# Query and key projections of the last four heads: both input halves in one product of 512 columns

**Profiler page.** One profiled execution on the slowest core, in us unless ns is written; L12 is line 12 of the kernel. 1 busy time (PEld: TensorE's weight loads), 2 busy tenths in 40 slices (PEclk: granted clock), 3 DMA queues, 4 the chain that ended last, 5 costly groups with the idle time before them and its releaser, 6 DMA issues.

```text
span 1400.5 us, 19109 instructions
## 1 busy us (share of the span) xinstructions
PE 1384.1 (99%) x6690; PEld 1147.7 (82%) x6690; DVE 1114.3 (80%) x939; ACT 941.3 (67%) x876; POOL 61.2 (4%) x79
## 2 busy tenths in 40 slices
PE   9999999999999999999999999999999999999997
PEld 8988888888877888888888888888888888888885
DVE  6776545556657888888888888888888888888897
ACT  5665443354557777777777777777777777777774
POOL 2001000000003000000000000000000000002000
PEclk9999999999999999999999999999999999999999
DMA  9945877655444999999999999999999999999993
GB/s 336 363 150 180 271 249 257 228 180 188 144 151 148 404 393 393 382 394 369 375 394 373 380 387 384 371 378 395 377 360 397 385 378 383 384 372 388 396 395 118
DMA packets 200750, 453.34 MB, mean 324 GB/s; under 512 B 7616, under 2 KB 30320, under 8 KB 200704
## 3 DMA queue, kind: packets, MB, share of 16 engines
q1 hardware_dynamic: 193280, 426.27, 83.5%
q0 software_dynamic: 7248, 26.38, 5.0%
q10 hardware_dynamic: 176, 0.07, 0.0%
HBM read 432.25 MB, written 20.45 MB: 323 GB/s over the span
## 4 chain that ended last, share of the span: by engine, by line
PE 81%; issue 16%; DVE 1%; ACT 1%; POOL 1%; DMA 0%; POOLq 0%; DVEq 0%; ACTq 0%
PE ps L941 24%; PE ps L943 24%; PE ps L942 24%; PE ps L1041 2%; PE ps L1488 1%; PE ps L1042 1%; PE ps L1074 1%; POOL qk L521 1%; PE ps L1003 1%; PE ps L1332 0%; PE ps L966 0%; DMA y_rows<-v 0%; PE ps L1213 0%; ACT w_hi L537 0%; PE ps L1453 0%
## 5 line engine op out<-in xcount | busy, mean ns | idle before, releaser
L1650 DVE TENSOR_TENSOR w_lo<-raw,w_hi 128x2048 fp32r<-128x2048 f32 x398 | 905.7, 2290 | 173.8 <-ACT w_hi L537 172.7
L537 ACT ACTIVATE w_hi<-raw 128x2048 fp32r<-128x2048 f32 x399 | 764.9, 1920 | 248.0 <-PE ps L943 222.8
L941 PE MATMUL ps<-w_hi,hT 128*128 128x512 f32 x1184 | 471.1, 398 | 0.4 <-DVE w_lo L1650 0.4
L943 PE MATMUL ps<-w_hi,hT 128*128 128x512 f32 x1184 | 462.4, 391 | 0.0
L942 PE MATMUL ps<-w_lo,hT 128*128 128x512 f32 x1184 | 461.3, 390 | 0.0
L943 PEld LDWEIGHTS ps<-w_hi,hT 128*128 128x128 f32 x1184 | 222.2, 188 | 47.9
L941 PEld LDWEIGHTS ps<-w_hi,hT 128*128 128x128 f32 x1184 | 222.4, 188 | 46.5 <-DVE w_lo L1650 1.2
L942 PEld LDWEIGHTS ps<-w_lo,hT 128*128 128x128 f32 x1184 | 222.7, 188 | 43.4
L941 PE MATMUL ps<-w_hi,aT_hi 128*128 128x512 f32 x520 | 202.5, 389 | 0.0
L943 PE MATMUL ps<-w_hi,aT_lo 128*128 128x512 f32 x520 | 202.4, 389 | 0.0
L942 PE MATMUL ps<-w_lo,aT_hi 128*128 128x512 f32 x520 | 202.3, 389 | 0.0
(11 more groups left out here) (226 smaller groups left out, 866.4 us busy)
## 6 DMA issues: line engine op xcount, KB each, us to landing
raw<-in_moe_w_gate_up SPq DMA_DIRECT2D x224, 1024.0 KB, 8.2
raw<-in_moe_w_down SPq DMA_DIRECT2D x112, 1024.0 KB, 7.5
raw<-in_dense_w_gate_up SPq DMA_DIRECT2D x22, 1024.0 KB, 6.0
raw<-in_chunk_w_qkv SPq DMA_DIRECT2D x12, 1024.0 KB, 5.1
raw<-in_diff_w_qkv SPq DMA_DIRECT2D x11, 1024.0 KB, 16.1
raw<-in_dense_w_down SPq DMA_DIRECT2D x11, 1024.0 KB, 4.9
y_rows<-qk POOLq DMA_DIRECT2D x9, 512.0 KB, 6.9
raw<-in_diff_w_o SPq DMA_DIRECT2D x4, 1024.0 KB, 12.2
```

The costliest lines, as they stand in the source:

```text
L537: act.activation(w_hi[:, at.split, :], raw[:, at.raw, :], ACT.Copy).then_inc(hi_ready, 1)
L941: pe.matmul(o, hi_a, hi_b, start=start, stop=False)
L943: return pe.matmul(o, lo_a, hi_b, start=False, stop=stop)
L1650: dve.tensor_tensor(w_lo[:, at.split, :], raw[:, at.raw, :], w_hi[:, at.split, :].bitcast(F32), ALU.subtract).then_inc(lo_ready, 1)
```

**Timings so far.**

| | before |
|---|---|
| median of 3 runs | 1404.26 us (1401.45 to 1404.82) |
| profiled execution, its own time | 1402.29 us |
| its span | 1400.5 us |
| mean granted TensorE clock | 0.998 |
| TensorE busy | 1384.1 us (99%), 6690 products |
| VectorE busy | 1114.3 us (80%), 939 instructions |
| ScalarE busy | 941.3 us (67%) |
| DMA | 453.34 MB, 324 GB/s mean |

**Reference program.**

```python
h = rmsnorm(x, attn_norm[i])
# layer 0, diff attention: 8 heads of two maps of 64
q, k, v = jnp.split(h @ w_qkv, 3, axis=-1)
p = softmax(q1 @ k1.T * scale + bias) - lam * softmax(q2 @ k2.T * scale + bias)
x = x + rmsnorm(p @ v, subln_g) * (1 - lam_init) @ w_o
x = x + swiglu(rmsnorm(x, ffn_norm[0]), w_gate_up, w_down)      # dense
# layer 1, chunk attention: 16 heads of 64, then 8 experts, 2 per token
q, k, v = jnp.split(h @ w_qkv, 3, axis=-1)
x = x + (softmax(q @ k.T * scale + bias) @ v) @ w_o
x = x + moe_swiglu(rmsnorm(x, ffn_norm[1]), router, w_gate_up, w_down)
out = rmsnorm(x, final_norm)
```

**Patch.** The last four heads' q and k blocks are computed as the first four's are: one product of the high weights with both input halves (512 columns, one PSUM bank a block), and one of the low weights with the high half, added to the first 256 columns of that bank. A block now fills a bank, so a unit pair fills banks 0 to 3, which hold the values (v) and the blocks of the unit pair before. VectorE scales both halves of a bank and adds them, two blocks at a time: the first two after half of the second unit (`pair_half`), the others after the whole. The wait counts of `qk_ok` follow.

```diff
@@ -161,6 +161,7 @@
         last_aT_hi = sb("last_aT_hi", [P, 512], F32R)
         last_aT_lo = sb("last_aT_lo", [P, 512], F32R)
         take = sb("take", [P, TT, SLOTS])
+        low_sums = sb("low_sums", [P, 2, SEQ])
         put = sb("put", [P, SEQ], F32R)
 
         cst = sb("cst", [P, C_WIDTH])
@@ -236,6 +237,7 @@
         tr_mm = sem("tr_mm")
         hT_hi_ok, hT_lo_ok = sem("hT_hi_ok"), sem("hT_lo_ok")
         qk_ok, v_ok = sem("qk_ok"), sem("v_ok")
+        pair_half = sem("pair_half")
         sc_mm, sc_ok = sem("sc_mm"), sem("sc_ok")
         ex_ok, pr_ok = sem("ex_ok"), sem("pr_ok")
         pT_mm, pT_ok = sem("pT_mm"), sem("pT_ok")
@@ -1043,16 +1045,23 @@
                                        start=False, stop=kk == KT - 1)
                 mm.then_inc(units_used, 1)
 
-            def narrow_part(at, b, kh, m):
+            def split_part(at, order, kh, m, summed=None, v_out=None):
 
                 h, l = unit(at, 4)
-                o, cols = ps[:, b + m // 2, (m % 2) * SEQ:(m % 2 + 1) * SEQ], slice(m * P, (m + 1) * P)
+                place = order.index(m)
+                if kh == 0 and place % 2 == 0 and summed is not None:
+                    pe.wait_ge(qk_ok, summed + place // 2)
+                if kh == 0 and place == 2 and v_out is not None:
+                    pe.wait_ge(v_ok, v_out)
+                cols = slice(m * P, (m + 1) * P)
                 for k in range(4):
                     kk = 4 * kh + k
-                    mm = mm3(o, h[:, k, cols], l[:, k, cols], hT_hi[:, kk, :], hT_lo[:, kk, :],
-                             kk == 0 and m % 2 == 0, kk == KT - 1 and m % 2 == 1)
-                if m == 3:
+                    pe.matmul(ps[:, m, :], h[:, k, cols], hT[:, kk], start=kk == 0, stop=False)
+                    mm = pe.matmul(ps[:, m, 0:SEQ], l[:, k, cols], hT_hi[:, kk, :], start=False, stop=kk == KT - 1)
+                if place == 3:
                     mm.then_inc(units_used, 1)
+                if kh == 1 and place == 1:
+                    mm.then_inc(pair_half, 1)
 
             def rows_part(at, b, kh, k, high=hT_hi, low=hT_lo):
 
@@ -1097,6 +1106,7 @@
 
             def first_layer(at, wo):
 
+                order = (2, 3, 0, 1)
                 first_units()
                 inverse_roots(0)
                 pe.wait_ge(biasv_ok, 2)
@@ -1112,41 +1122,41 @@
                         pe.wait_ge(qk_ok, 2)
                         head_scores(0)
 
-                narrow_part(at + 6, 2, 0, 0)
+                split_part(at + 6, order, 0, order[0], v_out=1)
                 head_scores(1)
-                for m in range(1, 4):
-                    narrow_part(at + 6, 2, 0, m)
+                for m in order[1:4]:
+                    split_part(at + 6, order, 0, m, v_out=1)
                 head_transposes(0)
 
-                narrow_part(at + 7, 2, 1, 0)
+                split_part(at + 7, order, 1, order[0])
                 head_scores(2)
-                narrow_part(at + 7, 2, 1, 1)
+                split_part(at + 7, order, 1, order[1])
                 pe.wait_ge(v_ok, 1)
                 head_output(0)
-                narrow_part(at + 7, 2, 1, 2)
+                split_part(at + 7, order, 1, order[2])
                 head_transposes(1)
-                narrow_part(at + 7, 2, 1, 3)
+                split_part(at + 7, order, 1, order[3])
                 head_scores(3)
 
-                narrow_part(at + 8, 0, 0, 0)
+                split_part(at + 8, order, 0, order[0], summed=3)
                 head_output(1)
-                for m in range(1, 3):
-                    narrow_part(at + 8, 0, 0, m)
+                for m in order[1:3]:
+                    split_part(at + 8, order, 0, m, summed=3)
                 head_transposes(2)
-                narrow_part(at + 8, 0, 0, 3)
-
-                narrow_part(at + 9, 0, 1, 0)
+                split_part(at + 8, order, 0, order[3], summed=3)
+
+                split_part(at + 9, order, 1, order[0])
                 head_output(2)
-                for m in range(1, 3):
-                    narrow_part(at + 9, 0, 1, m)
+                for m in order[1:3]:
+                    split_part(at + 9, order, 1, m)
                 head_transposes(3)
-                narrow_part(at + 9, 0, 1, 3)
-
-                pe.wait_ge(qk_ok, 3)
+                split_part(at + 9, order, 1, order[3])
+
+                pe.wait_ge(qk_ok, 5)
                 rows_part(at + 10, 2, 0, 0)
                 head_output(3)
                 rows_part(at + 10, 2, 0, 1)
-                pe.wait_ge(qk_ok, 4)
+                pe.wait_ge(qk_ok, 6)
                 head_scores(4)
                 for k in range(2, 4):
                     rows_part(at + 10, 2, 0, k)
@@ -1225,60 +1235,61 @@
 
             def second_layer(at, wo):
 
+                order = (0, 1, 2, 3)
                 pair_unit(at, 0, 1, 0, fresh=True)
                 pair_unit(at + 1, 0, 1, 1, fresh=True)
                 inverse_roots(1)
                 pair_unit(at + 2, 4, 1, 0, rrow_last=True)
                 pair_unit(at + 3, 4, 1, 1)
 
-                pe.wait_ge(qk_ok, 5)
+                pe.wait_ge(qk_ok, 7)
                 for k in range(4):
                     rows_part(at + 4, 2, 0, k)
                 for k in range(4):
                     rows_part(at + 5, 2, 1, k)
                     if k == 1:
-                        pe.wait_ge(qk_ok, 6)
+                        pe.wait_ge(qk_ok, 8)
                         pair_scores(0)
 
-                narrow_part(at + 6, 0, 0, 0)
+                split_part(at + 6, order, 0, order[0], v_out=3)
                 pair_scores(1)
-                for m in range(1, 4):
-                    narrow_part(at + 6, 0, 0, m)
+                for m in order[1:4]:
+                    split_part(at + 6, order, 0, m, v_out=3)
                 map_transposes(0, 0)
 
-                narrow_part(at + 7, 0, 1, 0)
+                split_part(at + 7, order, 1, order[0])
                 map_transposes(0, 1)
-                narrow_part(at + 7, 0, 1, 1)
+                split_part(at + 7, order, 1, order[1])
                 pair_scores(2)
-                narrow_part(at + 7, 0, 1, 2)
+                split_part(at + 7, order, 1, order[2])
                 map_transposes(1, 0)
                 pe.wait_ge(v_ok, 3)
                 pair_output(0)
-                narrow_part(at + 7, 0, 1, 3)
+                split_part(at + 7, order, 1, order[3])
                 map_transposes(1, 1)
                 pair_scores(3)
 
-                narrow_part(at + 8, 2, 0, 0)
+                split_part(at + 8, order, 0, order[0], summed=9)
                 pair_output(1)
-                for m in range(1, 3):
-                    narrow_part(at + 8, 2, 0, m)
+                for m in order[1:3]:
+                    split_part(at + 8, order, 0, m, summed=9)
                 map_transposes(2, 0)
-                narrow_part(at + 8, 2, 0, 3)
+                split_part(at + 8, order, 0, order[3], summed=9)
                 map_transposes(2, 1)
 
-                narrow_part(at + 9, 2, 1, 0)
+                split_part(at + 9, order, 1, order[0])
                 pair_output(2)
-                for m in range(1, 3):
-                    narrow_part(at + 9, 2, 1, m)
+                for m in order[1:3]:
+                    split_part(at + 9, order, 1, m)
                 map_transposes(3, 0)
-                narrow_part(at + 9, 2, 1, 3)
+                split_part(at + 9, order, 1, order[3])
                 map_transposes(3, 1)
 
-                pe.wait_ge(qk_ok, 7)
+                pe.wait_ge(qk_ok, 11)
                 rows_part(at + 10, 0, 0, 0)
                 pair_output(3)
                 rows_part(at + 10, 0, 0, 1)
-                pe.wait_ge(qk_ok, 8)
+                pe.wait_ge(qk_ok, 12)
                 pair_scores(4)
                 for k in range(2, 4):
                     rows_part(at + 10, 0, 0, k)
@@ -1710,12 +1721,15 @@
                 link(dve.tensor_tensor(both, ps[:, b:b + 4, SEQ:2 * SEQ], r, ALU.mult))
                 dve.tensor_tensor(tile, tile, both, ALU.add).then_inc(qk_ok, 1)
 
-            def narrow_scaled(n, b, last_unit):
-
-                dve.wait_ge(units_used, last_unit.count())
-                r = rrow[:].unsqueeze(1).broadcast_to([P, 4, SEQ])
-                dve.tensor_tensor(qk[:, 4 * n:4 * n + 4, :], ps[:, b:b + 2, :].rearrange("p b (m c) -> p (b m) c", m=2),
-                                  r, ALU.mult).then_inc(qk_ok, 1)
+            def split_sums(n, b, done, count):
+
+                dve.wait_ge(done, count)
+                r = rrow[:].unsqueeze(1).broadcast_to([P, 2, SEQ])
+                tile = qk[:, 4 * n + b:4 * n + b + 2, :]
+                link(dve.tensor_tensor(tile, ps[:, b:b + 2, 0:SEQ], r, ALU.mult))
+                both = low_sums[:]
+                link(dve.tensor_tensor(both, ps[:, b:b + 2, SEQ:2 * SEQ], r, ALU.mult))
```

(13 more changed lines are left out.)

**Effect.** The edit hardly moved the run time (+0.22%).

| | before | after |
|---|---|---|
| median | 1402.95 us (1401.30 to 1405.97, 12 runs) | 1405.47 us (1403.34 to 1407.73, 12 runs) |
| ratio | | 1.0022, 95% interval 1.0014 to 1.0029 |
| profiled execution, its own time | 1402.29 us | 1404.71 us |
| its span | 1400.5 us | 1402.9 us |
| TensorE busy, products | 1384.1 us, 6690 | 1383.8 us, 6562 |

The change made the kernel slower by 0.22%, about 3.1 us by the ratio and 2.5 us by the medians: the ratio, with its interval, is estimated from the single runs and is not the quotient of the medians. That lies within 0.3%, but it is a real loss where about none had been forecast.

What follows compares the result with a forecast made beforehand. The prediction took TensorE's issue rate as the bound and summed -1.1 + 0.4 + 1.0 = +0.3 us, called nothing beside runs before of 1401.45 to 1404.82 us. It gave 1404.0 us, range 1401.0 to 1406.5 us.

Steps and rivals of the forecast that it cites:

- TensorE bounds the stage: Where the change acts, TensorE's own issue rate sets the pace; it waited only 0.8 us for VectorE between 337 and 420 us.
- the product form gains little: Products of 512 and 256 columns replace three of 256: 6 to 10 ns on 128 steps, 0.8 to 1.3 us gained.
- Both places of new wait: TensorE's transposes wait for VectorE's probabilities: 0.4 us new in layer one, 1.0 us more in layer two.
- the estimate: VectorE's six two-block operations, about 0.65 us apiece, take 3.8 us instead of 1.2 us, four times, about 10 us more.
- the sum -1.1 + 0.4 + 1.0 = +0.3 us: Product gain, new wait in layer one and added wait in layer two together: +0.3 us, called nothing beside the runs before.
- the strongest counter-case: VectorE's later work piles up; TensorE waits about 1.5 us at three or four more places: 1409.5 us; slower by over 0.3%: 0.07.
- the values of the layers were drained in time for the banks to be used anew: Values drained before banks 0 and 1 are rewritten: this wait seemed met with 0.5 to 1 us to spare.

**Why the prediction of no change was wrong.**

The main cause of the loss is that VectorE's new sums stand in front of the scores and probabilities of heads that TensorE waits for next, at one place in each layer, and above all in layer two. With VectorE's order altered so that neither place holds TensorE up (in layer one the low half of a weight unit put later, in layer two the first sum behind the probabilities) the changed kernel took 1401.82 us, ratio 1.0000 to the kernel before (interval 0.9991 to 1.0009), against 1.0022 (1.0014 to 1.0029) as it was. With only the sum of layer two moved it was 1.0007 (0.9998 to 1.0016). And the kernel before with nothing new but idle VectorE operations where the early sums would stand, three for each sum, had a ratio of 1.0028 (1.0017 to 1.0038): the loss without the product form.

- **TensorE bounds the stage, and the product form gains little: right, but the gain was set too high.** The forecast was a gain of 0.8 to 1.3 us, taken as 1.1 us in the sum, from steps of one block and one k tile every 0.347 us instead of every 0.353 us. With the waits gone the two stretches between scores (from the scores of the first head to those of the fifth in layer one, of the second pair to the fifth in layer two) came to 71.13 us instead of 71.85 us, a gain of 0.7 us. At the place of the change the steps that follow one another took 0.352 us after and 0.358 us before on average. Fewer weight loads buy little here: the columns are the same 768 a step.
- **Both places of new wait were named rightly, and their sizes were too small.** TensorE would wait for the probabilities, since VectorE does its new sums ahead of them: the forecast was 0.4 us in layer one and 1.0 us more in layer two. Heads and pairs counted from 0: from TensorE's output of head 1 to its transposes of head 2, layer one took 3.54 us before (64.72 to 68.26 us) and 4.19 us after (63.21 to 67.40 us): +0.65 us. In layer two the way from the scores of pair 2 to the transposes of pair 1 grew from 3.38 to 4.55 us: +1.17 us. Beside the kernel with VectorE's order altered, the changed kernel took 0.80 us more between the scores in layer one and 1.17 us more in layer two, 2.0 us in all against a forecast of 1.4 us. One reason can be read off: each linked operation of two blocks took 0.69 us and the next began 0.72 us after its start, so a sum cost 2.1 us instead of the 1.9 us that the estimate had used. With the wait as it is, TensorE's own gain up to there only makes the wait longer, since the transposes stand behind VectorE. The two stretches together grew by 1.25 us, where the forecast had +0.3 us.
- **The step that failed outright is that a wait was priced by its own length alone, in the sum -1.1 + 0.4 + 1.0 = +0.3 us.** A term for the clock was missing. In the trace of the kernel before with late VectorE work, TensorE's clock fell to half for 3.4 us at 362.6 us, 1.5 us after a wait of 2.1 us had ended, which costs up to 1.7 us more. That kernel's ratio of 1.0028 (1.0017 to 1.0038) is above the 1.0014 that its waits add by their length. It does not happen in each execution: two traces of the changed kernel (one of them with a few idle products, whose result nobody reads, at 426 to 434 us) did not have it at this place. What speaks for it there is the granted clock of whole executions, as a mean over the runs of each kernel. In one row the wait is filled with eight idle products:

| kernel | wait in layer two | runs | mean granted clock | x span, us lost | scores to scores, us | ratio |
|---|---|---|---|---|---|---|
| before | 0.8 us | 51 | 0.9972 | 4.0 | 71.85 | 1 |
| before, idle products at 426 to 434 us | 0.8 us | 11 | 0.9971 | 4.1 | 71.87 | 0.9999 |
| changed, VectorE's order altered in both layers | 0.8 us | 11 | 0.9968 | 4.5 | 71.13 | 1.0000 |
| changed, sum of layer two moved | 0.8 us | 11 | 0.9968 | 4.5 | 71.92 | 1.0007 |
| changed, wait filled with idle products | 2.0 us, filled | 11 | 0.9968 | 4.5 | 73.09 | 1.0013 |
| changed, idle products at 426 to 434 us | 2.0 us, empty | 11 | 0.9962 | 5.4 | 73.11 | 1.0013 |
| changed | 2.0 us, empty | 12 | 0.9961 | 5.5 | 73.10 | 1.0022 |
| before, VectorE late | 2.1 us, empty | 8 | 0.9960 | 5.6 | 75.50, with a fall of the clock | 1.0028 |

The lost time is one less the clock, times the span. The 31 runs of the three kernels with an empty wait of 2.0 or 2.1 us have a mean clock of 0.9961, the 33 runs of the changed kernels where it is 0.8 us or filled 0.9968. A single run, and to a degree a mean of 11, is rough: the lost time holds the end of the execution too, where TensorE has run out of work and a low clock costs nothing. There the clock stood at half for 5.0 to 8.2 us in the eight traces, which counts as 2.5 to 4.1 us lost. Here is the same stretch in the kernel with VectorE's order altered and in the changed one:

```profile
1392.00:1394.00 2.00, 0.00 (x0) 0.00 (x0) 1.11 (x4) 0.49 (x2) 0.73 (x1) 0.50 0.04 8
```

```profile
1392.00:1394.00 2.00, 0.68 (x3) 0.19 (x2) 2.00 (x4) 0.00 (x0) 0.00 (x0) 1.00 0.04 8
```

The changed kernel lost 1.25 us between the scores and, by this rough measure, 1.5 us by the clock, 2.75 us in all, beside 3.1 us measured (interval 2.0 to 4.1 us). Of the way from the forecast +0.3 us to 2.75 us, 0.4 us are the gain set too high, 0.6 us the waits set too short and 1.5 us the clock. The Trainium skill, "TensorE: Matmul & The Clock Gate", Part 1, says that the clock gate was seen at half and at full rate, nothing between, and that it is set by how busy the engine has lately been. The traces here agree as to the levels, with stretches at 1.00 and at 0.50, and show one fall 1.5 us after an empty stretch and two empty stretches of 2.0 us with none behind them.

What stays open: that the order of VectorE's work makes the loss is shown by the runs; how much of it is clock is not. The clock's part in the changed kernel rests on one trace of another kernel and on mean clocks that are given to three decimals a run. The times of the changed kernel with an empty and with a filled wait (ratios 1.0022 and 1.0013) have overlapping intervals, and with an empty wait and idle products elsewhere it had 1.0013 too. The clock's loss with VectorE's order altered is 0.5 us above that of the kernel before; whether that is more than scatter was not tried. A fall of the clock at about 434 us, in the router's thin stretch, came in some traces of either kind of kernel; whether it comes more often in one of them is not known.

- **The rest of the forecast:** the strongest counter-case, that VectorE's later work piles up at three or four more places and gives 1409.5 us, did not come: no other wait appeared between the scores, and the values of the layers were drained in time for the banks to be used anew. The time of 1405.47 us lies in the forecast range of 1401.0 to 1406.5 us, and the change is under 0.3% as forecast, but partly because the range was wide beside a change of 3 us. The forecast also did not follow its own sum: +0.3 us was called nothing, and the 1404.0 us given lie 0.3 us under the 1404.26 us then known. The direction was at hand in the rows: two new waits larger than the gain.

**What to carry to other kernels.**

When an engine that sets the pace gains a few ns on each of many products at the cost of more work on its neighbour, lay the new work on the neighbour's timeline and look at the next thing that the first engine will wait for; idle time there is free only behind that thing. With the same sums the kernel took 3.1 us more than before where they held up the next probabilities, and no more than before where they did not. And look at the clock behind an empty wait of TensorE before pricing it by its length: of three traces here with an empty wait of 2.0 or 2.1 us one had 3.4 us at half clock soon after.

**What the runs showed of the hardware.**

In one trace a TensorE wait of 2.1 us was followed, 1.5 us after its end, by a granted clock of 0.50 for 3.4 us; in two traces a wait of 2.0 us at the same place was not, nor one of 0.8 us in four. Near 434 us, behind a stretch in which TensorE was busy for 1.61 of 2 us in the changed kernel, the clock fell in four of the eight traces, two with the wait of 0.8 us among them. Eight idle products of 512 columns in the wait (1.98 us) left the stage as long as it was, and the mean clock at 0.9968 instead of 0.9961. Splitting a VectorE operation in halves is not free: one multiply over four blocks took 1.22 us, one over two blocks 0.69 us.
